# Mixture-of-experts decoder step: the w_down loads of experts 1 to 31 begun by ScalarE on its own queue

**Profile.** One profiled execution on the slowest core, in us unless ns is written; L12 is line 12 of the kernel. 1 busy time (PEld: TensorE's weight loads), 2 busy tenths in 40 slices (PEclk: granted clock), 3 DMA queues, 4 the chain that ended last, 5 costly groups with the idle time before them and its releaser, 6 DMA issues.

```text
span 1274.9 us, 14247 instructions
## 1 busy us (share of the span) xinstructions
PE 1152.8 (90%) x5550; PEld 528.1 (41%) x5550; DVE 422.8 (33%) x773; ACT 220.1 (17%) x397; POOL 63.1 (5%) x67
## 2 busy tenths in 40 slices
PE   5997988888999999999999989999999999999984
PEld 3662877867433333333333333333333333333331
DVE  2123876533423222333222222322322222222325
ACT  2120322121202111112111111111211111111112
POOL 0003234300000000000000000000000000000000
PEclk9998998798989999999999999999999999999997
DMA  8859764463698999999999999999999999999991
GB/s 316 328 213 369 244 149 117 144 264 133 249 413 338 427 429 427 428 428 429 428 428 429 428 429 428 428 430 428 429 428 428 429 428 428 429 428 430 428 419 39
DMA packets 46394, 460.39 MB, mean 361 GB/s; under 512 B 6621, under 2 KB 7473, under 8 KB 18682
## 3 DMA queue, kind: packets, MB, share of 16 engines
q1 hardware_dynamic: 40120, 448.35, 84.1%
q0 software_dynamic: 2752, 9.47, 3.6%
q10 hardware_dynamic: 3490, 2.13, 0.7%
HBM read 455.28 MB, written 4.65 MB: 361 GB/s over the span
## 4 chain that ended last, share of the span: by engine, by line
PE 57%; DMA 32%; DVE 6%; ACT 3%; ACTq 1%; issue 1%; DVEq 0%; SPq 0%
DMA ring<-in_w_up 30%; PE bank L1100 20%; PE bank L1146 11%; PE bank L881 6%; PE bank L1133 3%; PE bank L1069 3%; PE bank L1008 2%; DMA ring<-in_w_ada 2%; PE bank L922 2%; PE bank L1116 2%; PE bank L1088 1%; DVE ring L1382 1%; ACT arena L687 1%; ACTq L516 1%; PE bank L838 1%
## 5 line engine op out<-in xcount | busy, mean ns | idle before, releaser
L1100 PE MATMUL bank<-ring,arena 128*64 128x512 f32 x2048 | 457.7, 596 | 42.6 <-DMA ring<-in_w_up 41.9
L1100 PEld LDWEIGHTS bank<-ring,arena 128*64 128x64 f32 x2048 | 141.3, 137 | 333.0 <-issue 249.5
L1146 PE MATMUL bank<-ring,arena 128*64 128x512 f32 x1024 | 226.5, 595 | 0.0
L1656 DVE COPY arena<-bank 128x512 f32<-128x512 f32 x32 | 22.1, 692 | 555.9 <-PE bank L1100 555.9
L1146 PEld LDWEIGHTS bank<-ring,arena 128*64 128x64 f32 x1024 | 73.7, 138 | 147.1 <-issue 141.1
L881 PE MATMUL bank<-arena,ring 128*128 128x264 f32 x448 | 108.0, 400 | 1.8 <-DVE arena L1315 1.8
L881 PEld LDWEIGHTS bank<-arena,ring 128*128 128x128 f32 x448 | 87.2, 198 | 17.3 <-issue 2.4
L1705 DVE TENSOR_TENSOR arena<-arena,bank 128x512 f32<-128x512 f32 x128 | 79.3, 682 | 2.2 <-PE bank L1133 2.2
L725 ACT ACTIVATE arena<-bank 128x512 f32<-128x512 f32 x32 | 19.1, 597 | 339.0 <-PE bank L1146 339.0
L1667 DVE TENSOR_TENSOR arena<-bank,bupT 128x512 f32<-128x512 f32 x64 | 44.0, 688 | 82.2 <-PE bank L1116 82.2
L1133 PE MATMUL bank<-arena 64*128 64x512 f32 x256 | 65.4, 630 | 1.5 <-DVE arena L1730 0.8
(11 more groups left out here) (265 smaller groups left out, 795.3 us busy)
## 6 DMA issues: line engine op xcount, KB each, us to landing
ring<-in_w_up SPq DMA_DIRECT2D x128, 2048.0 KB, 33.3
ring<-in_w_down SPq DMA_DIRECT2D x64, 2048.0 KB, 30.4
ring<-in_w_ada SPq DMA_DIRECT2D x24, 1024.0 KB, 13.0
ring<-in_w_in SPq DMA_DIRECT2D x14, 1024.0 KB, 18.1
ring<-in_w_o SPq DMA_DIRECT2D x4, 1024.0 KB, 7.0
ring<-in_state_hgrn POOLq DMA_DIRECT2D x4, 512.0 KB, 7.9
arena<-sample_values POOLq DMA_DIRECT2D x4, 512.0 KB, 12.0
out_hgs<-ring POOLq DMA_DIRECT2D x4, 512.0 KB, 4.8
```

The source lines that it names most:

```text
L1100: last = mm(bank[64 * half:64 * half + 64, b, :], xe[:, par, k % 4, k // 4, :], pairs[:, slot, col:col + 512], start=(k == 0), stop=(k == ...
L1146: last = mm(bank[64 * half:64 * half + 64, 5, :], actT[:, k, :], pairs[:, slot, D * kk + 512 * half:D * kk + 512 * half + 512], start=(k = ...
```

**Starting point.**

- time, median of 3 runs: 1273.66 us (1268.64 to 1274.15)
- profiled execution, its own time: 1276.64 us
- its span in the trace: 1274.9 us
- TensorE matmul busy: 1152.8 us (90%)
- VectorE, ScalarE busy: 422.8 us, 220.1 us
- sync engine's queue q1: 448.35 MB, 84.1% of 16 DMA engines' span
- chain that ended last: PE 57%, DMA 32%, DVE 6%, ACT 3%
- mean granted TensorE clock: 0.968 of full speed

**Reference program.**

```python
def expert_block(args):
    xblk, e = args
    u = xblk @ w_up[e] + b_up[e]              # w_up: 32 x 1024 x 2048
    glu, lin = jnp.split(u, 2, axis=-1)
    glu = jnp.minimum(glu, SWIGLU_LIMIT)
    lin = jnp.clip(lin, -SWIGLU_LIMIT, SWIGLU_LIMIT)
    act = glu * jax.nn.sigmoid(SWIGLU_ALPHA * glu) * (lin + 1.0)
    return act @ w_down[e] + b_down[e]        # w_down: 32 x 1024 x 1024
```

**Modification.** ScalarE begins the two w_down loads of expert e at the head of its body e (e from 1 to 30), and those of expert 31 behind its loop. The waits for the slots, the slots, the sources and the semaphores that a load raises stay the same. The sync engine leaves these loads out and keeps all w_up loads and the w_down loads of expert 0.

```diff
+        def down_load(eng, i, e, s, q=0):
+            slot = expert_slot(i)
+            if i >= PAIRS:
+                name, value = expert_released(i - PAIRS, q)
+                eng.wait_ge(sem(name), value)
+            eng.dma_start(pairs[:, slot, :].rearrange("p (a n) -> p a n", a=4),
+                          w_down[bass.ds(e, 1), 4 * P * s:4 * P * s + 4 * P, :].rearrange("e (p a) n -> p (e a) n", a=4)
+                          ).then_inc(sem(f"pair{slot}"), 16)
...
                 for t, (kind, k) in enumerate(seq):
+                    if kind == "down" and i0 > UPS:
+                        continue
                     reuse(i0 + t, q)
                     load(i0 + t, e + 1 if kind == "up" else e, kind, k)
...
-            for s in range(DOWNS):
-                i = UPS + LOADS * (NE - 1) + s
-                reuse(i)
-                load(i, NE - 1, "down", s)
-
             sp.wait_ge(sem("up_done"), NE)
...
-            def body(e, par, count):
+            def body(e, par, count, i0, q=0):
+                if i0 > UPS:
+                    for s in range(DOWNS):
+                        down_load(act, i0 + UP_FIRST + s, e, s, q)
                 take_gathered(e + 1)
                 take_gates(e)
                 take_tokens(e + 1, 1 - par)
...
+            for s in range(DOWNS):
+                down_load(act, UPS + LOADS * (NE - 1) + s, NE - 1, s)
             take_gates(NE - 1)
             glu_sigmoid(NE - 1, 2 * (NE - 1))
```

More of the change, by code:

```diff
@@ L739, in _ @@
             for e in range(PEEL):
-                body(e, e % 2, 2 * e)
+                body(e, e % 2, 2 * e, UPS + LOADS * e)
             with act.Fori(0, LOOPS) as q:
                 for r in range(UNROLL):
-                    body(q * UNROLL + (PEEL + r), (PEEL + r) % 2, q * (2 * UNROLL) + 2 * (PEEL + r))
+                    body(q * UNROLL + (PEEL + r), (PEEL + r) % 2, q * (2 * UNROLL) + 2 * (PEEL + r),
+                         UPS + LOADS * (PEEL + r), q)
+            for s in range(DOWNS):
+                down_load(act, UPS + LOADS * (NE - 1) + s, NE - 1, s)
             take_gates(NE - 1)
```

**Effect.** New time over old: 1.077, so slower.

| | before | after |
|---|---|---|
| time, median | 1271.15 us (1266.66 to 1274.15) | 1369.39 us (1363.36 to 1375.09) |
| span of the profiled execution | 1274.9 us | 1369.9 us |
| TensorE matmul busy | 1152.8 us | 1178.4 us |
| bytes moved, mean rate over the span | 460.39 MB, 361 GB/s | 460.38 MB, 336 GB/s |
| chain that ended last: TensorE, DMA | 57%, 32% | 46%, 44% |

The ratio is 1.077 (95% interval 1.072 to 1.082), four runs of each on the same chip: 98 us slower. The forecast was 1304 us with a range up to 1340: right in direction, far too small.

The account below looks back on a forecast made before the run. Loads were taken to bound the expert loop; a second w_down load 2.9 us late made rounds 0.9 us longer, 26 us over some 29 rounds, plus perhaps a few: 1304 us, 8 times in 10 between 1272 and 1340.

Parts of the forecast that it names:

- the loads bound the expert loop: Expert loop: six 2 MiB loads take 29.4 us at 428 GB/s; TensorE waits only 2.0 us of that, for w_up.
- ScalarE begins the pair after its copy: Start of the w_down loads: behind ScalarE's copy of the w_up product, at 826.8, slots empty for 16 to 20 us.
- the second load is the one that is late: Second w_down load of an expert: wanted 15.9 us after the start, lands at 18.8, so 2.9 us late.
- equal shares of the rate: Sync and ScalarE queues, while both load: assumed to share the rate equally, w_up being through after 13.4 us.
- the sync engine's queue holds 6.7 us of w_up: Sync queue when ScalarE's loads start: about 6.7 us of w_up left, beside 9.8 us of w_down.
- the pair is through after 16.5 to 16.8 us: The two w_down loads: end after 16.5 us, or 16.8 with the next w_up beside them, before start and receipt.
- 2 us on top for start and receipt: Start and receipt of the w_down loads: estimated at 2 us, bounded by 3.6 us from a 512 KB store.
- a landing after 18.8 us: Second w_down load: lands 18.8 us after the start, with start and receipt included, 2.9 us late.
- nothing lost at the end: Last w_down pair: has the rate to itself and TensorE already stalls there, so no time is lost.
- the row that was read as a stall: Last w_down product before the change: 8.39 us for a product of 7.04, taken as TensorE already stalling.
- The forecast of 26 us: Whole expert loop: 0.9 us more a round over some 29 rounds; short queues running dry may add a few.
- the shares were worse than equal: Case of worse than equal queue shares: the round nears 33 us and the time 1370 us; no separate chance given.

**Why it came out slower, and by three times as much as forecast.**

The main cause: ScalarE does the starts in the order of its stream, and at the head of its body they stand behind the copy of the finished w_up product. In the round from 892 us the two w_down loads were begun 0.2 us behind the start of that copy, where their slots had been free for 18 to 22 us. From then until the second load was there, at 912.85, the DMA engines moved 4.3 MB of w_up besides the 4.2 MB of the pair, with nearly equal shares while both had work (2.46 MB to 2.69 MB in 12 us). The second load landed 20.6 us after the start of the pair, and TensorE waited 1.6 us in front of the first half of the w_down product and 2.4 us in front of the second. The second half of the w_down product, the w_up product behind it, the copy and the next start close a loop, which took 31.0 to 31.4 us in the steady rounds at full clock, against 29.4 us that the loads need.

With the same queue and the pair begun some 20 us earlier the kernel took 1278.5 us, against 1369.4 with the late start and 1271 to 1275 before; that shows the start and not the queue to be the cause. With the pair begun 7 us earlier it took 1281.6 us. With only one load of the two begun late it took 1278.5 us, and with both as late but ahead of the next w_up load on a single queue 1288.3 us. So it takes both: the late start, and w_up at half of the rate beside 4 MiB of w_down. One round of the changed kernel shows the same: the last pair of the loop was begun as late, at 1305.45 us, but no w_up was left to load; its second load was there after 12.6 us, and the round lasted 27.0 us, TensorE's own time.

Point by point:

- Forecast: the loads bound the expert loop, one queue moves 428 GB/s without a gap, and TensorE has 2 us to spare, so a round takes 29.4 us. Right for the later rounds. It was taken for all 29, and that failed: measured from one copy of the finished w_up product to the next, the kernel before had a mean round of 28.7 us ((1237.3 - 404.6) / 29), because seven rounds from 404.6 to 593.2 us lasted only 26.9 each, TensorE's own time, on loads that stood ready in the ring. The changed kernel has 31.6 to 35.2 us for its first seven rounds there. This is 0.7 us a round, 20 us in all, that the forecast didn't see.
- Forecast: ScalarE begins the pair after its copy, with the slots empty for 16 to 20 us, and the second load is the one that is late. Right; the wait of 2.4 us in front of the second half of the w_down product is the one that the loop pays. The first load is late as well, by 1.6 us, which the forecast left out; that wait ends before the second load is there and costs nothing more. The start stands 0.2 us behind the beginning of the copy and not 0.6 us, behind its end.
- Forecast: equal shares of the rate. Right: 2.69 MB to 2.46 MB in 12 us, with the joint rate unharmed at 429 GB/s. The Trainium skill, page "DMA: Bandwidth & Descriptors", section "Queues, rings and completion order", says that each DMA engine goes round robin between the queues that have work. This trace agrees: in pieces of half a microsecond either queue moves anything from nearly nothing to 0.23 MB, and over 12 us they come out nearly even.
- Forecast: the sync engine's queue holds 6.7 us of w_up when the pair is begun, and the pair is through after 16.5 to 16.8 us. This term of the sum was too small, and it is the step that failed in the steady rounds: two w_up loads stood there nearly whole, one begun at 888.7 us and one that the same w_up product had let go at 892.2. In the 20 steady full rounds of the changed kernel 4.2 to 4.4 MB of w_up moved before the second w_down load was there, 9.8 to 10.3 us at 428 GB/s; with the pair's 4.19 MB that is 19.6 to 20.1 us.
- Forecast: 2 us on top for start and receipt. The first w_down packets moved some 3.6 us after the start, more than that; but w_up had the full rate meanwhile, and the second load was there 0.3 to 0.6 us behind the time of the bytes. So this term was too large for the second load. Together the two terms gave a landing after 18.8 us, and measured were 20.1 to 20.6; the steady rounds at full clock took 31.0 to 31.4 us in place of 30.2 to 30.4. With the last round, which lasted 27.0, this is 20 us in all.
- Not forecast: later landings. In eight rounds (the first seven and the one from 1176 us) the second load was there 20.5 to 23.1 us after the start, in four of them behind 4.8 to 5.7 MB of w_up, in others at a joint rate of only 388 to 403 GB/s. This is 12 us in all. Why these rounds differ stays open.
- Not forecast: the clock. The w_down product now follows a wait, and in nine rounds its second half, which the loop pays in full, took 5.2 to 5.35 us in place of 3.65, at a granted clock of 0.68 to 0.70, so partly at 1.2 instead of 2.4 GHz. This is 15 us. Over the whole kernel the busy time of the w_down products grew from 226.5 to 251.6 us, by 25 us. The other 10 are no cost of the clock to the loop: 3.4 us lie in two slow first halves, which were done before the second load was there, and some 7 us in the split itself, as a product cut in two by a wait counts as 2 x 3.65 us in place of 7.04. In the kernel with the early start w_up products also fell to 5.3 us behind a wait, but there the loads bound the round and most of it is hidden. No run isolates this part.
- Forecast: nothing lost at the end, as the last pair has the rate to itself and TensorE already stalls there, 8.39 us for a product of 7.04. The outcome is right: from the last copy of a w_up product to the end of the span it is 37.6 us before (1274.9 - 1237.3) and 37.7 after (1369.9 - 1332.2). The reason was misread. In the kernel before no DMA moved during that product; its first 3.7 us ran at a granted clock of 0.64, after a stretch in which TensorE had been idle for 2.35 us, and that is the longer time. After, the two halves ran at full clock behind waits of 0.4 and 1.1 us. So the equality is partly luck, and the row that was read as a stall was the one sign of what a product behind a wait could cost.

The forecast of 26 us, plus 20, 20, 12 and 15, is 93 us; another 1.6 us were lost ahead of the first of these rounds, and the two spans differ by 95. The forecast had named 1370 us as the time if the shares were worse than equal; they were equal, so that agreement is chance.

**What to carry to other kernels.**

A load goes to the engine that can begin it when its slot comes free, not to the one that has the least work: in an in-order stream it waits for all that stands before it, and the lead it loses must be compared with its landing time. That time is set by all bytes that move before the load is through, what is queued on the other queue included: here 8.5 MB and not 4.2. If the start of a load stands behind the use of the load before, they form a loop; add it up once, and if it exceeds the time of the loads, every round pays the difference. The Trainium skill, page "DMA: Bandwidth & Descriptors", section "Issuing engines are not separate DMA queues", says that starting loads from several engines saves only the sequencer's time; here the rate stayed at 428 GB/s with one or two queues, and a start took 0.34 us on an engine that wasn't the bottleneck, so there was nothing to gain and 98 us to lose.

**What the hardware showed that was not expected.**

- A load that starts on an idle queue beside a busy one waited about 3.6 us for its first packets (892.24 to between 895.5 and 896 us). When the other queue was idle too, a pair begun at 1305.45 us had packets moving within 1.0 us.
- A short queue beside a deep one is served ahead of its turn: begun at the free slot on its own queue, a w_down load landed after 16.4 us, and after 31 us at the same place in the single queue, at the same joint rate. The w_up loads landed after 35.2 us, as before (35.0), and no w_down wait was left.
- Why the w_down product ran partly at half clock in some rounds and not in others, after waits of the same length (5.35 us behind a wait of 2.18 us, 3.65 behind one of 2.20), stays open.
